# Statistics sums moved to the value products' bank, queries started one unit earlier, and the last item rearranged, in a four-layer decoder trunk

## The chip, the cores and the metric

The kernel runs on all 8 cores of one Trainium2 chip. Each core has half of one batch element's sequence (4096 tokens) and works alone. The metric is the device time of the slowest core in microseconds (us). PE is TensorE, DVE is VectorE, ACT is ScalarE, POOL is GpSimd, SP is SyncE; PEld is the weight load of TensorE.

## The reference, cut to what matters

```
for l in range(4):
    shift, scale, gate = split(c_act @ ada_w[l] + ada_b[l], 3)
    if l < 2:
        y = pool_mixer(modulate(rmsnorm(x, norm_g[l]), shift, scale), ...)
    else:
        if l == 2:
            kb, vb = shared_kv_blocks(x, ...)          # one K/V for layers 2 and 3
        h = modulate(rmsnorm(x, norm_g[l]), shift, scale)
        q, z = split(h @ w_in, 2)
        p = exp(q k + pos_bias) / (sum + exp(sink))     # window of 128, blocks of 128
        y = ((p @ v) * silu(z)) @ w_out
    x = x + gate * y
return rmsnorm(x, final_g)
```

Width 1024, 16 heads of 64 in two K/V groups, c (the condition) one vector for each batch element.

## The kernel before

Layers 0 and 1 (phase A) fill the first 1590 us or so and are not touched. Phase B is layers 2 and 3. It is cut into 16 items of 512 tokens: items 0 to 7 are layer 2, items 8 to 15 are layer 3 on the same tokens. There is no scheduler: each engine has its order written out by hand (`pe_b`, `scalar_b`, `vector_b`, `sync_b`), and every instruction waits for named events. Where this text says middle items, it means items 1 to 7; late items are 8 to 14; the last item is 15.

An item consists of these pieces of work, each 128 output rows wide where it is a projection (8 matmuls over the 1024 inputs, one PSUM bank):

- `h` (8 chunks, DVE, `dve_bh`): the normed and scaled input, written to `h2` (tile hb). It needs `rs`, the inverse norm: ACT squares the input (`act_bsq`, tile xsq), DVE adds the squares to 2 chunks (`dve_badd`), PE sums them over the partitions with a matrix of ones (`pe_bstats`, pq<-xsq,ones), and ACT takes a logarithm and an exponential (`act_brs`, rs).
- `q` (8 projections, `pe_q`, pq<-hb,wq; evicted by `act_q`) and the gate `z` (8 projections, `pe_bz`, pq<-hb,wz; evicted with a Silu by `act_bz`, tile z). In items 0 to 7 the keys and values of the item too (`pe_kv`; its input is normed by `dve_nk` and written by `act_hk`).
- 8 units of attention, u = 4 blocks x 2 K/V groups. Unit u: scores (`pe_scores`, ps<-kd), exponential (`act_exp`, tile P, two halves), times the bias table (`dve_pT`), value product (`pe_pv`, pv<-vx,P), division by the sum (`dve_post`: den, reciprocal, otm), transposition (`pe_tr`, pv<-identb,otm), product with the gate (`dve_bm`, tile m).
- the output projection (8 projections, `pe_out`, pq<-m,wo) and the residual (`dve_bres`, xb/stg<-pq,mods). For items 8 to 15 a last norm (`act_fsq`, `dve_badd`, `pe_bstats` with key ("f", n), `act_brs`) and `dve_y`, and the store of y.

These pieces overlap by one item: while the units of item n run, PE fills in the output projections of item n-1 (units 0 to 3) and the queries of item n+1 (units 4 to 7); at the end of the item come the gate products of item n+1. Scores of unit 0 of item n+1 stand ahead of the last gate product.

PSUM: `pq[2]` and `pq[3]` are two banks that all projections and the statistics take in turn (`b_bank`): whoever wants a bank waits until the reader of its last but one user is done. `pv` is a pair of banks for the value products, the transposed result lies in the same pair, so value product u+1 waits for `dve_bm` of u. `ps` holds the scores of one unit in two halves.

`xn` is a single buffer of the item's input, `sp_n` loads it (2048 KB), and `xr01`/`xr2` hold the residual in three halves of 1024 KB. All of SP's DMAs go through one queue in program order.

Of the kernel before, what the change touches and what calls it, by code (L numbers as in the profile page):

```python
# [53 lines left out]
class Engine:  # L54
# [49 lines left out]
    def reciprocal(self, *a, **k):  # L104
# [9 lines left out]
          "d_c0 d_c1 d_c2 d_c3 d_n d_r0 d_r1 d_r2 d_q0 d_q1 d_q2 d_bq d_bz d_bo d_kv d_eb d_xk").split()  # L114
# [50 lines left out]
def build_nc():  # L165
# [38 lines left out]
    with contextlib.ExitStack() as st:  # L204
# [803 lines left out]
        def xrh(q):  # L1008

            return xr2[:, :] if q % 3 == 2 else xr01[:, q % 3, :]  # L1010

        def stat_bank(key):

            return pb[0] if key in (-1, 0) else pq[banks[("st", key)]]
# [51 lines left out]
        def pe_out(pe, n, c):  # L1066
            b = b_bank(pe, ("bo", n, c), ("v_res", ("b", n, c)))
            pe.wait_ge("d_bo", bl(n))
            pe.wait_ge("v_bm", (n, 7))
            for k in range(8):  # L1070
                ins = pe.matmul(b[:, :], lhsT=wo2[:, k * 1024 + c * 128:k * 1024 + (c + 1) * 128], rhs=zv(m2, n, k),
                                start=(k == 0), stop=(k == 7))
            ins.then_inc("p_bo", (n, c))
# [30 lines left out]
        def pe_bstats(pe, key, T=512):  # L1104
# [11 lines left out]
            ins.then_inc("p_stat", ("b", key))  # L1116

# [17 lines left out]
        def pe_b(pe):  # L1135
# [19 lines left out]
            for n in range(16):  # L1155
                for u in range(8):
                    if u == 0:
                        if n > 0:
                            pe_out(pe, n - 1, 0)
                            pe_out(pe, n - 1, 1)  # L1160
                        pe_scores(pe, n, 1)
                        if n > 0:
                            pe_out(pe, n - 1, 2)
                        pe_pv(pe, n, 0)
                        if 0 < n < 8:

                            pe_bstats(pe, n + 1)
                        continue
                    if u < 7:
                        pe_scores(pe, n, u + 1)  # L1170
                    if u in (1, 4):
                        pe_tr(pe, n, u - 1)
                    if u == 4 and n == 7:
                        pe_bbias(pe, 3, 0)
                    if u < 4 and n > 0:
# [14 lines left out]
                if n == 7:  # L1190
                    pe_bbias(pe, 3, 1)
                if n < 15:
                    for c in range(8):
# [5 lines left out]
                if n == 15:  # L1199
                    for c in range(8):  # L1200
                        pe_out(pe, 15, c)
                    pe_bstats(pe, ("f", 15))
# [6 lines left out]
        def act_bsq(act, n, which=(0, 2, 4, 6)):  # L1209
# [8 lines left out]
            act.wait_ge("d_n", n)  # L1218
# [9 lines left out]
            for c in which:  # L1228
                act.activation(out=sq2[:, c * 512:(c + 2) * 512], in_=xn[:, c * 512:(c + 2) * 512],
# [75 lines left out]
        def scalar_b(act):  # L1305
# [19 lines left out]
            for n in range(16):  # L1325
                for u in range(8):
# [3 lines left out]
                    if u > 4 and n < 15:  # L1330
                        act_q(act, n + 1, 2 * (u - 5) + 1)
                    if u < 7:
                        act_exp(act, n, u + 1, 1)
                    if u == 0 and 0 < n < 8:
                        act_brs(act, n + 1)
                    if u >= 4 and n < 15:
                        act_q(act, n + 1, 2 * (u - 4))
                    if n > 8 and 1 <= u <= 4:
                        act_fsq(act, n - 1, 2 * (u - 1))
                    if n > 8 and u == 6:  # L1340
                        act_brs(act, ("f", n - 1))
                    if n < 7 and u >= 5:
                        for c in range(3 * (u - 5), min(8, 3 * (u - 4))):
                            act_hk(act, n + 1, c)
                if n < 15:
                    act_q(act, n + 1, 7)
                if n < 7:
                    act_k(act, n + 1)
                if n < 15:
                    for c in range(8):  # L1350
# [7 lines left out]
                    if 7 <= n < 14:  # L1358
                        act_brs(act, n + 2)
            for c in range(0, 8, 2):  # L1360
# [117 lines left out]
        H_EARLY = ((0, 1), (2, 3), (4, 5), (6, 7), (), (), (), ())  # L1478
        H_LATE = ((), (0, 1), (2, 3, 4), (5, 6, 7), (), (), (), ())

        def vector_b(dve):
# [7 lines left out]
            for n in range(16):  # L1489
                for u in range(8):  # L1490
                    if u in (1, 4):
                        dve_bm(dve, n, u - 1)
                    if u == 4 and n == 7:
                        dve_bbias(dve, 3, 0)
                    if n > 0:
                        for c in ((0, 1, 2), (3,), (5,), (7,))[u] if u < 4 else ():
                            dve_bres(dve, n - 1, c)
# [3 lines left out]
                    if u not in (0, 3, 7):  # L1501
# [3 lines left out]
                    if n < 15:  # L1505
                        for c in (H_LATE if 0 < n < 8 else H_EARLY)[u]:
# [6 lines left out]
                    if u in (6, 7) and n > 8:  # L1513
                        for c in range(4 * (u - 6), 4 * (u - 6) + 4):
                            dve_y(dve, n - 1, c)
                dve_bm(dve, n, 7)
                if n < 7:
                    dve_kv(dve, n + 1)
                if n == 7:
                    dve_bbias(dve, 3, 1)  # L1520
# [6 lines left out]
            dve_badd(dve, ("f", 15))  # L1527
# [25 lines left out]
        def sp_n(sp, n):  # L1553
# [5 lines left out]
            else:  # L1559
                sp.wait_ge("v_h", ("b", n - 1, 7))  # L1560
                sp.wait_ge("a_sq", ("b", n - 1, 6))
                if n - 1 < 8:
# [203 lines left out]
```

## Time and profile before

| | us |
|---|---|
| median of 3 runs | 2719.97 |
| lowest and highest run | 2694.97, 3079.83 |
| profiled execution, own time | 2690.58 |
| its span, slowest core (4) | 2688.9 |
| spans of the 8 cores | 2668.2 to 2688.9 |

The span is the time from the first to the last instruction of the slowest core. The own time of the profiled execution is 1.7 us longer. All positions below are microseconds from the start of the span.

### The profile page before, as it was taken

The page shows a single profiled execution, that of the slowest core. Times are in us where ns is not written, and L with a number is a line of the kernel's source. Part 1 is how long each engine was busy: PE and PEld are TensorE (multiplying, and loading weights), DVE is VectorE, ACT ScalarE, POOL GpSimd, SP SyncE. Part 2 cuts the span into 40 slices and gives each one's busy share as a digit, 9 for nine tenths or more (in the row PEclk, how much of TensorE's full clock was granted, in tenths as well). Part 3 has the DMA queues.
Part 4 walks back from the last instruction along what each step waited for, and adds up shares of the span by engine and source line. Part 5 has one row for each costly group of instructions (what it writes and reads, how often), then busy time and mean ns, then how long its engine had stood idle before and what let it go on. Part 6 is the DMA issues. An engine that isn't in the chain of part 4 may idle for free.

```text
span 2688.9 us, 42071 instructions; the slowest of 8 cores (2668.2 to 2688.9 us)
## 1 busy us (share of the span) xinstructions
PE 2441.1 (91%) x14246; PEld 1158.4 (43%) x14246; DVE 1623.9 (60%) x3398; ACT 1172.7 (44%) x1577; POOL 46.2 (2%) x86
## 2 busy tenths in 40 slices
PE   3999999999998999999999978888888888888885
PEld 1554444444445444444444434444444443343342
DVE  3838656766435766687666625655565455555666
ACT  2424322443243432234322545555555455555552
POOL 0100000000000000000000000000000000000000
PEclk7999999999999999999999989999999999999997
DMA  9845445442235454445432331222223232222212
GB/s 243 138 135 134 121 115 109 107 114 87 69 122 175 95 139 124 138 109 149 136 122 80 121 141 63 95 95 95 94 95 151 86 126 95 95 95 95 94 63 79
DMA packets 48622, 304.97 MB, mean 113 GB/s; under 512 B 6240, under 2 KB 6240, under 8 KB 27232
## 3 DMA queue, kind: packets, MB, share of 16 engines
q1 hardware_dynamic: 39312, 232.56, 24.4%
q0 software_dynamic: 9104, 69.74, 13.5%
q8 instruction: 121, 1.98, 0.3%
q14 instruction: 85, 0.70, 0.1%
HBM read 276.32 MB, written 95.68 MB: 138 GB/s over the span
## 4 chain that ended last, share of the span: by engine, by line
PE 61%; DVE 16%; issue 9%; DMA 7%; ACT 4%; SPq 1%; DVEq 1%; ACTq 0%; POOLq 0%
PE pb L72 40%; PE pq L72 18%; DMA stg<-adaT 5%; DVE xb L102 3%; DVE hb L102 3%; DVE sS L99 2%; PE pv L72 2%; DVE P L93 2%; ACT L78 2%; DVE stg L102 1%; DMA wz<-adaT 1%; ACT P L78 1%; DMA xs_d<-xb 1%; PE ps L72 1%; DVE m L93 1%
## 5 line engine op out<-in xcount | busy, mean ns | idle before, releaser
L72 PE MATMUL pb<-hb,wu 128*128 128x512 bf16 (+2 forms) x2304 | 479.4, 365 | 27.9 <-DVE hb L102 23.1
L72 PE MATMUL pb<-hb,wz 128*128 128x512 bf16 (+2 forms) x2304 | 471.9, 363 | 3.7 <-DVE bias_sb L90 3.7
L72 PE MATMUL pb<-mb,wo 128*128 128x512 bf16 (+1 forms) x2176 | 456.5, 371 | 0.5 <-DVE mb L93 0.3
L78 ACT ACTIVATE zb<-pb,bias_sb 128x512 bf16<-128x512 f32 (+2 forms) x288 | 178.1, 653 | 580.4 <-PE pb L72 524.8
L78 ACT ACTIVATE P<-ps 128x1024 bf16<-128x1024 f32 x256 | 250.4, 1022 | 229.1 <-PE ps L72 228.9
L72 PEld LDWEIGHTS pb<-hb,wu 128*128 128x128 bf16 x2304 | 219.6, 99 | 278.1 <-issue 40.7
L72 PEld LDWEIGHTS pb<-hb,wz 128*128 128x128 bf16 x2304 | 217.0, 98 | 246.2 <-issue 7.1
L72 PEld LDWEIGHTS pb<-mb,wo 128*128 128x128 bf16 x2176 | 209.0, 98 | 245.3 <-issue 6.6
L78 ACT ACTIVATE ub<-pb,asw 128x512 f32<-128x512 f32 (+2 forms) x288 | 187.2, 655 | 287.5 <-PE pb L72 255.9
L72 PE MATMUL pq<-m,wo 128*128 128x512 bf16 x1024 | 258.1, 402 | 45.1 <-ACT rs L78 34.2
L72 PE MATMUL pq<-hb,wq 128*128 128x512 bf16 x1024 | 249.2, 382 | 9.7 <-DVE hb L102 9.4
L99 DVE TENSOR_TENSOR_SCAN sS<-ub,cs 128x512 f32<-128x512 f32 x192 | 246.3, 1283 | 16.5 <-ACT ub L78 12.1
L102 DVE SCALAR_TENSOR_TENSOR xb<-pb,mods,xb 128x512 f32<-128x512 f32 (+2 forms) x144 | 101.4, 708 | 234.4 <-PE pb L72 234.2
L72 PE MATMUL pq<-hb,wz 128*128 128x512 bf16 x1024 | 230.2, 380 | 11.4 <-ACT z L78 11.4
L93 DVE TENSOR_TENSOR xsq<-xsq 128x2048 bf16<-128x2048 bf16 (+3 forms) x86 | 78.9, 917 | 225.6 <-ACT xsq L78 221.1
L93 DVE TENSOR_TENSOR P<-P,E 128x1024 bf16<-128x1024 bf16 x256 | 165.9, 684 | 61.8 <-ACT P L78 61.8
L102 DVE SCALAR_TENSOR_TENSOR hb<-xb,gs,rs 128x512 bf16<-128x512 f32 (+2 forms) x272 | 180.1, 723 | 1.7 <-ACT rs L78 1.6
L78 ACT ACTIVATE xsq<-xb 128x1024 bf16<-128x1024 f32 (+2 forms) x158 | 155.5, 1018 | 48.9 <-DVE xb L102 21.0
L72 PEld LDWEIGHTS pq<-m,wo 128*128 128x128 bf16 x1024 | 98.1, 102 | 177.9 <-issue 90.4
L93 DVE TENSOR_TENSOR mb<-mb,zb 128x512 bf16<-128x512 bf16 (+1 forms) x272 | 102.2, 410 | 106.3 <-ACT zb L78 105.7
L102 DVE SCALAR_TENSOR_TENSOR stg<-stg,cb 128x1024 f32<-128x1024 f32 x96 | 116.3, 1219 | 69.0 <-DMA stg<-adaT 68.9
L72 PEld LDWEIGHTS pq<-hb,wz 128*128 128x128 bf16 x1024 | 97.5, 98 | 136.2 <-issue 26.3
(113 smaller groups left out, 1946.8 us busy)
## 6 DMA issues: line engine op xcount, KB each, us to landing
stg<-adaT SPq DMA_DIRECT2D x96, 512.0 KB, 4.2
xs_d<-xb SPq DMA_DIRECT2D x43, 1024.0 KB, 4.6
xb<-xs_d SPq DMA_DIRECT2D x38, 1024.0 KB, 7.1
xb<-xs_d SPq DMA_DIRECT2D x16, 2048.0 KB, 8.2
xb<-xf SPq DMA_DIRECT2D x16, 1024.0 KB, 7.9
y<-xb SPq DMA_DIRECT2D x11, 1024.0 KB, 3.9
stg<-xs_d SPq DMA_DIRECT2D x10, 1024.0 KB, 7.3
wz<-adaT SPq DMA_DIRECT2D x16, 512.0 KB, 23.8
```

Of the source, the lines that this page charges most:

```text
L72: return Issued(self, self.eng and self.eng.matmul(*a, **k))
L78: return Issued(self, self.eng and self.eng.activation(*a, **k))
L93: return Issued(self, self.eng and self.eng.tensor_tensor(*a, **k))
L99: return Issued(self, self.eng and self.eng.tensor_tensor_scan(*a, **k))
L102: return Issued(self, self.eng and self.eng.scalar_tensor_tensor(*a, **k))
```

## The change

Statistics sums for the input norm (items 1 to 15) go to the bank `pv`, in the last gate products of the item before, for middle items as for late ones; the two halves of `xn` are loaded separately and squared during gate products 1 to 4; the `h` chunks are made two in each of units 0 to 3, in units 0 and 3 ahead of the division; the first query product stands behind the value product of unit 3, so the eighth is done before unit 7's value product, and the first gate product stands behind that. Output projection 3 is cut into two halves of 4 matmuls around unit 0's transposition. In the last item each unit has one output projection of item 14, in two halves; the last norm of item 14 comes after the units; the squares of item 15 are summed by PE over 8 chunks (`pe_fsum`) without DVE's additions; the second half of item 15's residual has its own place in `xn`, and the last store is cut into four.

```
+            if isinstance(key, tuple) and key[1] < 15:
+                return pq[banks[("st", key)]]
+            return pb[0] if key in (-1, 0) else pv
...
+            elif isinstance(key, tuple):
+                b = b_bank(pe, ("st", key), ("a_rs", ("b", key, 0)))
             else:
-                b = b_bank(pe, ("st", key), ("a_rs", ("b", key, 0)))
+                b = pv
+                free_bank(pe, "pv")
+                reader["pv"] = [("a_rs", ("b", key, 0))]
...
+        def pe_fsum(pe, c):
+            if c == 0:
+                free_bank(pe, "pv")
+            pe.wait_ge("a_sq", ("b", ("f", 15), c))
+            for i in (c, c + 1):
+                ins = pe.matmul(pv[:, 0:512], lhsT=ones[:], rhs=sq2[:, i * 512:(i + 1) * 512], start=(i == 0), stop=(i == 7))
+            if c == 6:
+                ins.then_inc("p_stat", ("b", ("f", 15)))
...
+                pe_pv(pe, n, 0)
+                if n > 0:
+                    pe_out(pe, n - 1, 3, 0, 4)
+                pe_scores(pe, n, 2)
+                pe_tr(pe, n, 0)
+                if n > 0:
+                    pe_out(pe, n - 1, 3, 4, 8)
...
                     if u >= 4 and n < 15:
-                        pe_q(pe, n + 1, 2 * (u - 4))
+                        pe_q(pe, n + 1, 2 * u - 7)
                     pe_pv(pe, n, u)
...
-                    if u >= 4 and n < 15:
-                        pe_q(pe, n + 1, 2 * (u - 4) + 1)
-                    if u != 3:
-                        pe_tr(pe, n, u)
+                    if 3 <= u < 7 and n < 15:
+                        pe_q(pe, n + 1, 2 * u - 6)
+                    if u == 7 and n < 15:
+                        pe_bz(pe, n + 1, 0)
+                    pe_tr(pe, n, u)
...
+            pe_scores(pe, 15, 1)
+            for u in range(8):
+                pe_out(pe, 14, u, 0, 4)
+                pe_pv(pe, 15, u)
+                pe_out(pe, 14, u, 4, 8)
+                if u < 6:
+                    pe_scores(pe, 15, u + 2)
+                pe_tr(pe, 15, u)
+            pe_bstats(pe, ("f", 14))
+            for c in range(8):
+                pe_out(pe, 15, c)
+                if c in (4, 6):
+                    pe_fsum(pe, c - 4)
+            pe_fsum(pe, 4)
+            pe_fsum(pe, 6)
...
-                        if n < 7 and c >= 4:
-                            act_bsq(act, n + 2, (2 * (c - 4),))
-                        if 7 <= n < 14 and 1 <= c <= 4:
+                        if n < 14 and 1 <= c <= 4:
                             act_bsq(act, n + 2, (2 * (c - 1),))
                     act_exp(act, n + 1, 0, 0)
                     act_exp(act, n + 1, 0, 1)
-                    if 7 <= n < 14:
+                    if n < 14:
                         act_brs(act, n + 2)
...
+            for u in range(8):
+                dve_post(dve, 15, u)
+                if u < 7:
+                    dve_pT(dve, 15, u + 1)
+                dve_bm(dve, 15, u)
+                dve_bres(dve, 14, u)
+            dve_badd(dve, ("f", 14))
             for c in range(8):
                 dve_bres(dve, 15, c)
+                if c > 2:
+                    dve_y(dve, 14, c - 3)
...
+            for hf in range(2):
+                if 0 < n <= 8:
+                    sp.wait_ge("a_hk", (n - 1, 4 * hf + 3))
+                sp.dma_start(out=xn[:, hf * 2048:(hf + 1) * 2048],
+                             in_=xs_d[n % 8][:, hf * 2048:(hf + 1) * 2048]).then_inc("d_n%d" % hf, n, 16)
```

PE, the end of item 13 and the start of item 14, before (pq<-xsq,ones is the statistics sum, ps the scores, m,wo the output projections):

```order
L72 MATMUL pq<-hb,wz 128x512 x56
L72 MATMUL ps<-hb,kd 128x512 x4
L72 MATMUL pq<-xsq,ones 128x512 x2
L72 MATMUL pq<-hb,wz 128x512 x8
L72 MATMUL pq<-m,wo 128x512 x16
L72 MATMUL ps<-hb,kd 128x512 x4
L72 MATMUL pq<-m,wo 128x512 x8
L72 MATMUL pv<-vx,P 128x96 x16
L72 MATMUL ps<-hb,kd 128x512 x4
L75 MATMUL pv<-identb,otm 128x128 x4
```

The same place now, from unit 7's value product on:

```order
L72 MATMUL pv<-vx,P 128x96 x16
L72 MATMUL pq<-hb,wz 128x512 x8
L75 MATMUL pv<-identb,otm 128x128 x4
L72 MATMUL pq<-hb,wz 128x512 x48
L72 MATMUL ps<-hb,kd 128x512 x4
L72 MATMUL pv<-xsq,ones 128x512 x2
L72 MATMUL pq<-hb,wz 128x512 x8
L72 MATMUL pq<-m,wo 128x512 x16
L72 MATMUL ps<-hb,kd 128x512 x4
L72 MATMUL pq<-m,wo 128x512 x8
L72 MATMUL pv<-vx,P 128x96 x16
L72 MATMUL pq<-m,wo 128x512 x4
```

The sum has left the pair of banks pq for pv, one of the eight gate products stands ahead of the transposition, and half an output projection stands behind the first value product.

DVE, units 2 and 3 of item 14, before (hb<-xb,gs,rs are the `h` chunks, xb<-pq,mods,xb the residual, den and otm the division):

```order
L93 TENSOR_TENSOR m<-pv,z 128x4x128
L102 SCALAR_TENSOR_TENSOR xb<-pq,mods,xb 128x512
L102 SCALAR_TENSOR_TENSOR hb<-xb,gs,rs 128x512 x2
L102 SCALAR_TENSOR_TENSOR xb<-pq,mods,xb 128x512
L93 TENSOR_TENSOR den<-pv,esink 128x8
L105 RECIPROCAL den<-den 128x8
L93 TENSOR_TENSOR otm<-pv,den 128x512
L93 TENSOR_TENSOR P<-P,E 128x1024 x2
L102 SCALAR_TENSOR_TENSOR hb<-xb,gs,rs 128x512 x2
```

and now:

```order
L93 TENSOR_TENSOR m<-pv,z 128x4x128
L102 SCALAR_TENSOR_TENSOR xb<-pq,mods,xb 128x512
L102 SCALAR_TENSOR_TENSOR hb<-xb,gs,rs 128x512 x4
L102 SCALAR_TENSOR_TENSOR xb<-pq,mods,xb 128x512
L93 TENSOR_TENSOR den<-pv,esink 128x8
L105 RECIPROCAL den<-den 128x8
L93 TENSOR_TENSOR otm<-pv,den 128x512
```

All four `h` chunks of units 2 and 3 now stand ahead of unit 3's division.

PE, the end of the program, before (from unit 7 of item 15):

```order
L72 MATMUL pv<-vx,P 128x96 x16
L75 MATMUL pv<-identb,otm 128x128 x4
L72 MATMUL pq<-m,wo 128x512 x64
L72 MATMUL pq<-xsq,ones 128x512 x2
```

and now:

```order
L72 MATMUL pq<-m,wo 128x512 x4
L72 MATMUL pv<-vx,P 128x96 x16
L72 MATMUL pq<-m,wo 128x512 x4
L75 MATMUL pv<-identb,otm 128x128 x4
L72 MATMUL pq<-xsq,ones 128x512 x2
L72 MATMUL pq<-m,wo 128x512 x40
L72 MATMUL pv<-xsq,ones 128x512 x2
L72 MATMUL pq<-m,wo 128x512 x16
L72 MATMUL pv<-xsq,ones 128x512 x2
L72 MATMUL pq<-m,wo 128x512 x8
L72 MATMUL pv<-xsq,ones 128x512 x4
```

Item 14's last sum now stands between the units and item 15's output projections, and item 15's sum is spread behind them.

## Rows read from the trace of the kernel before

**Rows 1.** The page's busy time of each engine, share of the span, instructions.
```profile
PE 2441.1 (91%) x14246; PEld 1158.4 (43%) x14246; DVE 1623.9 (60%) x3398; ACT 1172.7 (44%) x1577; POOL 46.2 (2%) x86
```
**Rows 2.** Stretches: us; PE, PEld, DVE, ACT, POOL busy; granted clock; DMA share; GB/s.
```profile
1657.09:2131.45 474.36, 424.82 (x3072) 208.51 (x3072) 279.67 (x538) 271.49 (x343) 1.06 (x2) 0.98 0.27 103
2131.45:2607.98 476.53, 407.20 (x2716) 189.74 (x2716) 275.97 (x521) 261.44 (x312) 0.53 (x1) 0.97 0.25 93
2607.98:2688.90 80.92, 49.82 (x333) 24.21 (x332) 46.88 (x84) 28.70 (x31) 0.00 (x0) 0.80 0.17 66
```
**Rows 3.** Waits of PE, 1657 to 2608: us in total, times, longest.
```profile
PE pq L72 <- ACT rs L78: 34.2, 7, 5.0
```
**Rows 4.** Timeline, start of a late item: start, us, engine; idle before in brackets.
```profile
2268.40 1.89 PE L72 MATMUL pq<-hb,wz 128*128 128x512 bf16 x8
2271.09 1.28 ACT L78 ACT_TABLE_LOAD   x1
2272.39 1.94 ACT L78 ACTIVATE P<-ps 128x1024 bf16<-128x1024 f32 x2
2274.21 0.69 ACT L78 ACTIVATE rs<-pq,epsb 128x512 f32<-128x512 f32 x1
2275.15 5.14 PE L72 MATMUL pq<-m,wo 128*128 128x512 bf16 x16 [4.86 <-ACT rs L78]
```
**Rows 5.** Timeline, start of item 15, which has no statistics sum.
```profile
2608.52 1.90 PE L72 MATMUL pq<-hb,wz 128*128 128x512 bf16 x8
2616.06 1.89 PE L72 MATMUL pq<-m,wo 128*128 128x512 bf16 x8 [1.07 <-DVE xb L102]
2617.78 0.84 PE L72 MATMUL pv<-vx,P 128*128 128x96 bf16 x16
2620.21 0.38 PE L75 MATMUL pv<-identb,otm 128*128 128x128 bf16 x4 [1.05 <-DVE otm L93]
2621.18 0.42 DVE L93 TENSOR_TENSOR m<-pv,z 128x512 bf16<-128x512 bf16 x1
```
**Rows 6.** Timeline of a middle item, units 0 to 4.
```profile
1928.88 1.90 PE L72 MATMUL pq<-hb,wz 128*128 128x512 bf16 x8
1937.37 3.35 PE L72 MATMUL pq<-m,wo 128*128 128x512 bf16 x8 [1.07 <-DVE stg L102]
1945.20 0.85 PE L72 MATMUL pv<-vx,P 128*128 128x96 bf16 x16
1954.95 2.07 DVE L102 SCALAR_TENSOR_TENSOR hb<-xb,gs,rs 128x512 bf16<-128x512 f32 x3
1959.00 0.38 PE L75 MATMUL pv<-identb,otm 128*128 128x128 bf16 x4 [2.03 <-DVE otm L93]
1962.63 0.84 PE L72 MATMUL pv<-vx,P 128*128 128x96 bf16 x16
```
**Rows 7.** Timeline: value product 4 of a late item; value product 7 of a middle item and what follows.
```profile
2304.39 0.84 PE L72 MATMUL pv<-vx,P 128*128 128x96 bf16 x16
1909.14 0.85 PE L72 MATMUL pv<-vx,P 128*128 128x96 bf16 x16
1911.38 0.80 SPq L81 DMA_DIRECT2D xb<-xs_d  x2
1919.62 8.79 PE L72 MATMUL pq<-hb,wz 128*128 128x512 bf16 x40 [0.54 <-ACT z L78]
```
**Rows 8.** Timeline, end of the program.
```profile
2656.72 15.86 PE L72 MATMUL pq<-m,wo 128*128 128x512 bf16 x64 [2.40 <-DVE m L93]
2672.69 0.75 DVE L102 SCALAR_TENSOR_TENSOR xb<-pq,mods,xb 128x512 f32<-128x512 f32 x1 [0.97 <-PE pq L72]
2679.18 5.39 DVE L102 SCALAR_TENSOR_TENSOR xb<-xb,vecs_sb,rsf 128x512 f32<-128x512 f32 x8 [2.47 <-ACT rsf L78]
```
**Rows 9.** DMA issues: KB each, median us to landing; first in phase B, then whole span.
```profile
xb<-xs_d SPq DMA_DIRECT2D x22, 1024.0 KB, 7.0
wz<-adaT SPq DMA_DIRECT2D x16, 512.0 KB, 23.8
```

More of the change, by code:

```diff
@@ L1008, in xrh @@
         def xrh(q):
+            if q == 31:
+                return xn[:, 0:2048]
             return xr2[:, :] if q % 3 == 2 else xr01[:, q % 3, :]
         def stat_bank(key):
[L1014 removed]
+            if isinstance(key, tuple) and key[1] < 15:
+                return pq[banks[("st", key)]]
+            return pb[0] if key in (-1, 0) else pv
         def hkv(n, c):
@@ L1064, in pe_tr, with pe_out @@
             ins.then_inc("p_t", (n, u))
-        def pe_out(pe, n, c):
-            b = b_bank(pe, ("bo", n, c), ("v_res", ("b", n, c)))
+        def pe_out(pe, n, c, k0=0, k1=8):
+            if k0 == 0:
+                b = b_bank(pe, ("bo", n, c), ("v_res", ("b", n, c)))
+            else:
+                b = pq[banks[("bo", n, c)]]
             pe.wait_ge("d_bo", bl(n))
             pe.wait_ge("v_bm", (n, 7))
-            for k in range(8):
+            for k in range(k0, k1):
                 ins = pe.matmul(b[:, :], lhsT=wo2[:, k * 1024 + c * 128:k * 1024 + (c + 1) * 128], rhs=zv(m2, n, k),
                                 start=(k == 0), stop=(k == 7))
-            ins.then_inc("p_bo", (n, c))
+            if k1 == 8:
+                ins.then_inc("p_bo", (n, c))
         def pe_q(pe, n, c):
@@ L1349, in scalar_b @@
                 if n < 15:
-                    for c in range(8):
+                    for c in range(1, 8):
                         act_bz(act, n + 1, c)
-                        if n < 7 and c >= 4:
-                            act_bsq(act, n + 2, (2 * (c - 4),))
-                        if 7 <= n < 14 and 1 <= c <= 4:
+                        if n < 14 and 1 <= c <= 4:
                             act_bsq(act, n + 2, (2 * (c - 1),))
@@ L1488, in vector_b @@
             dve_pT(dve, 0, 0)
-            for n in range(16):
+            for n in range(15):
                 for u in range(8):
-                    if u in (1, 4):
-                        dve_bm(dve, n, u - 1)
+                    if u == 1:
+                        dve_bm(dve, n, 0)
                     if u == 4 and n == 7:
                         dve_bbias(dve, 3, 0)
-                    if n > 0:
-                        for c in ((0, 1, 2), (3,), (5,), (7,))[u] if u < 4 else ():
-                            dve_bres(dve, n - 1, c)
+                    if n > 0 and u == 0:
+                        dve_bres(dve, n - 1, 0)
+                        dve_bres(dve, n - 1, 1)
+                    if n < 15 and u in (0, 3):
+                        for c in H_UNIT[u]:
+                            dve_bh(dve, n + 1, c)
+                    if n > 0 and u < 4:
+                        dve_bres(dve, n - 1, (2, 3, 5, 7)[u])
                     dve_post(dve, n, u)
@@ L1500, in vector_b @@
                         dve_pT(dve, n, u + 1)
-                    if u not in (0, 3, 7):
+                    if u not in (0, 7):
                         dve_bm(dve, n, u)
@@ L1504, in vector_b @@
                         dve_bres(dve, n - 1, 2 * u + 2)
-                    if n < 15:
-                        for c in (H_LATE if 0 < n < 8 else H_EARLY)[u]:
+                    if n < 15 and u in (1, 2):
+                        for c in H_UNIT[u]:
                             dve_bh(dve, n + 1, c)
@@ L1524, in vector_b @@
                     dve_pT(dve, n + 1, 0)
+            for u in range(8):
[5 more added lines that the diff above has]
+            dve_badd(dve, ("f", 14))
             for c in range(8):
                 dve_bres(dve, 15, c)
-            dve_badd(dve, ("f", 15))
+                if c > 2:
+                    dve_y(dve, 14, c - 3)
+            for c in range(5, 8):
+                dve_y(dve, 14, c)
             for c in range(8):
@@ L1610, in sync_b @@
                     sp_q(sp, 2 * (n - 1) + 1)
+                if 8 < n < 15:
                     sp_r(sp, 2 * n + 1)
-            sp_q(sp, 30)
-            sp_q(sp, 31)
-            for i in range(3):
-                sp.wait_ge("d_q%d" % i, {0: 30, 1: 31, 2: 29}[i])
+            for i in range(4):
+                q = 30 + i // 2
+                sp.wait_ge("v_y", (15, 2 * i + 1))
+                sp.dma_start(out=y[7][:, i * 1024:(i + 1) * 1024],
+                             in_=xrh(q)[:, (i % 2) * 1024:(i % 2 + 1) * 1024]).then_inc("d_q%d" % (q % 3), (15, i), 16)
+            sp.wait_ge("d_q0", (15, 1))
+            sp.wait_ge("d_q1", (15, 3))
+            sp.wait_ge("d_q2", 29)
         def tensor_program(pe):
```

78 lines of the change are left out of this document (35 added, 43 removed).

## The prediction

> **What bounds the kernel now.** I read the page first: PE is busy 91% of the span [rows 1]. Then the busy time by stretch, since the change touches phase B alone. Seven middle items take 474.36 us, 67.8 each, of which PE is busy 424.82; seven late items take 476.53, 68.1 each, PE busy 407.20 [rows 2]. So PE is the bound, and what can be won is its idle time: 7.1 us in a middle item, 9.9 in a late one, besides time at the lower clock. Of the last 80.92 us PE is busy only 49.82, at a granted clock of 0.80 [rows 2]. Third, PE's waits: 34.2 us in 7 waits for ACT's rs, one in each late item [rows 3]. Fourth, the timeline around those waits. In a late item the last gate product starts at 2268.40. ACT loads its table at 2271.09, does the two exponentials of unit 0 from 2272.39, then the logarithm from 2274.21, which reads the statistics bank. The first output projection wants that bank, so it starts at 2275.15, 4.86 us late [rows 4]. It then shows 16 matmuls in 5.14 us, where 16 took 3.62 in the last item: half of them at 1.2 GHz in place of 2.4 GHz, 1.5 us lost.
>
> I count positions from S, the start of the last gate product (2268.40 late, 1928.88 middle, 2608.52 last item), and one product of 8 matmuls as 1.73 us (16 in 3.46, start to start).
>
> **Late items, part by part.** Before, value product 4 starts at S+35.99 (2304.39 - 2268.40, [rows 4, 7]), with one query product done. After the change nothing in the start of the item waits for the logarithm: it ends at S+6.5, and `pv` is first wanted by value product 0. Item 15 shows such a start without a statistics sum [rows 5]: output projection 2 at S+7.54 after a wait of 1.07 for DVE's residual, value product 0 at S+9.26, transposition at S+11.69, gate multiplication done at S+13.08. Two `h` chunks now stand between residuals 1 and 2; DVE waits there for projection 2 anyway (residual 1 ends near S+8.0, residual 2 can start near S+9.5, the chunks take 1.4), so I cost them at nothing; uncovered they would cost 1.4. Half of projection 3 and scores 2 fit between value product 0 and the transposition; the other half ends before the multiplication does. So value product 1 starts at S+13.25, with 0.17 for the semaphore.
>
> From there a middle item shows 17.43 us to value product 4 (1945.20 to 1962.63) with a wait of 2.03 for the division of unit 3 [rows 6]. Query product 0 goes into that wait, in front of transposition 3. But DVE now has four `h` chunks in front of that division instead of three (3 take 2.07, so 0.68 more): transposition 3 moves from +13.80 to +14.48. Behind it come scores 5 (0.84 with its gap) and query product 1 (1.74): value product 4 at +17.06, that is S+30.31, now with two query products done. The query product itself is covered: 2.03 of wait, 0.6 of scores moved behind and 0.68 of longer wait hold its 1.73 and the delay of its last input.
>
> Saving by then: 35.99 - 30.31 = 5.68. The product done ahead saves 1.73 at the end of the item, where the first gate product takes its place behind value product 7. The gap of 0.54 in front of the third gate product [rows 7], which is ACT's table load plus first Silu, goes too, because a transposition and a product now stand between. 5.68 + 1.73 + 0.54 = 7.95; seven items 7 x 7.9 = 55.
>
> Here a rule of the Trainium skill speaks against this start ("ScalarE: Activation LUTs", What ACT_TABLE_LOAD costs): a switch of table costs the load, about 1283 ns, and a drain of about 1380 ns. Here the load shows 1.28, and the exponential starts 1.30 behind the load's start [rows 4]; so no second part shows, the trace disagrees with the drain, and I take 1.30.
>
> **Middle items.** Value product 4 stands at S+33.75 before (1962.63 - 1928.88, [rows 6]); 33.75 - 30.31 = 3.44. The product ahead gives 1.73, the gap 0.54. Against that, the statistics sum stands in front of S now, 0.5, and the value projection of `pe_kv` waits for the first gate's Silu, by the same 1.30 of table and 0.7 of Silu about 0.4. Sum 3.44 + 1.73 + 0.54 - 0.9 = 4.8. This item lost 1.5 to the lower clock (8 matmuls in 3.35 against 1.89, [rows 5, 6]); of the seven, four show that, three do not and gain 3.3. 4 x 4.8 + 3 x 3.3 = 29; I take 28. It needs the second half of `xn` in time. Before, the whole load went out at 1911.38 and the third gate product started 8.24 later [rows 7]. Now the second half goes out at the same event, and its first square comes behind the eviction of the fourth gate product: 8.24 - 2.0 + 3.46 + 0.9 = 10.6 us. A load of 1024 KB takes 7.0 [rows 9]; slack 3.6.
>
> **Item 0** has no output projections; it gains the product ahead, less the 0.5 of extra chunk and sum order: 2.
>
> **Last item.** The scores of unit 1 stand in front now, and PE waits for the exponentials to S+6.1 without work, so I expect 1.5 of lower clock. Value product 0 at S+7.3. A unit then goes round the chain value product, division, transposition, multiplication: 2621.60 - 2617.78 = 3.82 [rows 5], with 0.17 makes 4.0, of which PE works 3.2. Unit 7's value product at S+35.3, its multiplication done at S+38.4, residual 7 of item 14 at 39.1, its square at 40.3, DVE's two additions 2.1, sum 0.75: item 15's projections start at S+43.4. Before: 2656.72 - 2608.52 = 48.2 [rows 5, 8], 4.8 saved. The two sums among the projections cost 0.9. From the last residual to the start of `dve_y` there were 6.5 us (2672.69 to 2679.18, [rows 8]); two additions go, but the new logarithm overwrites `rsf` and waits for four `dve_y` of item 14, 2.7 us, which leaves 5.2. The last store is 512 KB instead of 1024: 4.3 us from the last `dve_y` to the end of the span, now between 2 and 4.3, I take 3.6. 4.8 - 0.9 + 1.3 + 0.7 - 1.5 = 4.4; I take 4.
>
> **Sum.** 55 + 28 + 2 + 4 = 89. Against it: a start with gaps of 0.4 and 1.07 kept the full clock in item 15, but gaps of little more lost it in four of seven middle items. I put 4 of 14 starts at 1.5 each, 6. Net 83: 2690.58 - 83 = 2607.6, forecast 2608. That is on the scale of the profiled execution; the lowest run shown is 0.2% above it, the median 1.1%. On the median's scale it would be 2637.
>
> **Rivals.**
> 1. The clock. All 14 starts lose 1.5 instead of four, 15 us, and the units of item 15 run at 1.2 GHz, half a us longer each, 5. For it: the four middle items. Against: starts without it, among them item 15's. 2608 + 20 = 2628.
> 2. DVE takes over. It is busy 279.67 of 474.36 [rows 2], but the units are a chain through it. If the two `h` chunks of unit 0 are not covered, 1.4 x 14 = 20: 2628. Against: the gap in front of residual 2 above.
> 3. The load of `xn` in halves comes late (the other side). Place: middle items, ACT's third square, with the Silus behind it in order, and PE's gate products waiting for their banks. Late by 4 us beyond the slack takes the middle items' 28: 2636. From 3.6 + 7.0 + 83/7 = 22.5 us to landing on, the kernel is slower than before. Rows 9 have a load of 23.8, though in phase A and of another kind: (23.8 - 10.6) x 7 = 92, 2608 + 92 = 2700. Against: 7.0 median for just this form.
> 4. The start is bound by ACT's table load, which I have as 1.30. If the exponentials come 1.4 later than rows 4 show, every start moves: 1.4 x 14 = 20, 2628. The skill's rule above would do just that. No row speaks for it.
>
> **How the numbers follow.** Forecast 0.62 with a range of its own from 2585 to 2632; rival 1 0.15, rival 2 0.11, rival 3 0.10 (of it 0.03 slower than before), rival 4 0.02. About 2% is what a measurement of this kernel can tell from no change: 2637 on this scale. The forecast and rival 4 lie on the faster side, rivals 1 and 2, which may come together, for 0.16 of their 0.26, rival 3 for 0.02: faster 0.82, same 0.16, slower 0.02. The range goes from 2580 (gaps that I count as left go too: about 2 us an item) to 2660 (rivals 1 and 2 together are 2648, with a run a little above the profiled one).
>
> **What would show it.** Right: no wait of PE for rs at the start of late items, output projection 2 at S+7.5, value product 1 at S+13.3, value product 4 at S+30.3 in both kinds of item; late items 60.2 us, middle items 64; transposition 3 still waiting about 1.5 us for the division; item 15's projections at S+43. Wrong: gate products waiting for ACT's Silu behind a square (rival 3), `pv` waiting for rs, 8 matmuls in 3.4 us in most starts (rival 1), transposition 0 past S+12.5 (rival 2). The forecast falls if late items stay over 64 us.

## The result and the profile after

The profiled execution of the changed kernel takes 2605.59 us (span 2603.8, slowest core 2), against 2690.58 before. The ratio of the kernels is 0.9629, with a 95% interval from 0.9519 to 0.974. The median of the runs is 2732.77 us over four after and 2793.72 over four before; two of the four after, 2854.17 and 2973.68, were executions in which one die ran at a lower granted clock (0.82 to 0.89, against 0.98 on the other), and the ratios, here and in the table of the experiments, leave such executions out. The other two are 2605.59 and 2611.37, and a fifth execution, outside the median, took 2604.31.

The page's busy line, as [rows 1]; then the three stretches in the columns of [rows 2]. Like those of [rows 2] they are cut up to 1 us ahead of S, so they differ a little from the differences of S further down:

```profile
PE 2418.0 (93%) x14252; PEld 1152.1 (44%) x14252; DVE 1621.0 (62%) x3396; ACT 1170.5 (45%) x1577; POOL 46.2 (2%) x86
```
```profile
1656.78:2104.93 448.15, 416.69 (x3070) 204.72 (x3071) 278.34 (x536) 268.67 (x341) 1.06 (x2) 0.99 0.29 109
2104.93:2526.63 421.70, 392.11 (x2714) 186.77 (x2714) 274.72 (x520) 259.55 (x313) 0.53 (x1) 1.00 0.28 104
2526.63:2603.80 77.17, 49.91 (x338) 22.32 (x334) 45.01 (x82) 29.09 (x31) 0.00 (x0) 0.87 0.19 76
```

Middle items went from 474.36 to 448.15 and late items from 476.53 to 421.70. PE's busy time fell with them, by 8.1 and 15.1, though it has the same matmuls to do but for two records in each stretch; the granted clock is 0.99 and 1.00 where it was 0.98 and 0.97. PE's waits over items 1 to 14 have no line for rs any more, where [rows 3] had 34.2:

```profile
PE pv L75 <- DVE otm L93: 31.0, 60, 1.5
PE pq L72 <- DVE xb L102: 9.6, 9, 1.1
PE ps L72 <- ACT P L78: 5.7, 14, 0.4
```

The start of a late item, to be held against [rows 4] (start, us, engine; idle before in brackets):

```profile
2406.40 1.89 PE L72 MATMUL pq<-hb,wz 128*128 128x512 bf16 x8
2408.13 3.62 PE L72 MATMUL pq<-m,wo 128*128 128x512 bf16 x16
...
2409.09 1.28 ACT L78 ACT_TABLE_LOAD   x1
2410.39 1.94 ACT L78 ACTIVATE P<-ps 128x1024 bf16<-128x1024 f32 x2
...
2412.21 0.69 ACT L78 ACTIVATE rs<-pv,epsb 128x512 f32<-128x512 f32 x1
...
2412.47 0.39 PE L72 MATMUL ps<-q,kd 64*128 64x512 bf16 x2 [0.40 <-ACT P L78]
...
2413.93 1.89 PE L72 MATMUL pq<-m,wo 128*128 128x512 bf16 x8 [1.07 <-DVE xb L102]
2414.36 1.41 DVE L102 SCALAR_TENSOR_TENSOR hb<-xb,gs,rs 128x512 bf16<-128x512 f32 x2
2415.65 0.84 PE L72 MATMUL pv<-vx,P 128*128 128x96 bf16 x16
2415.93 0.75 DVE L102 SCALAR_TENSOR_TENSOR xb<-pq,mods,xb 128x512 f32<-128x512 f32 x1 [0.16 <-PE pq L72]
```

The logarithm still ends at S+6.5, but output projections 0 and 1 are done by then. PE stands 0.40 and 1.07 us, and every row shows full clock (8 matmuls in 1.89). The two `h` chunks in front of the third residual are covered: that residual waits 0.16 for PE and for nothing else.

The middle item has the same start now. Its value product 1 stands at S+13.33, and units 3 and 4 answer to [rows 6]: the first query product, the wait of transposition 3, and value product 4 at S+30.39:

```profile
1911.72 1.89 PE L72 MATMUL pq<-hb,wz 128*128 128x512 bf16 x8
...
1925.05 0.85 PE L72 MATMUL pv<-vx,P 128*128 128x96 bf16 x16 [0.40 <-DVE m L93]
...
1936.12 1.94 PE L72 MATMUL pq<-hb,wq 128*128 128x512 bf16 x8
1939.52 0.38 PE L75 MATMUL pv<-identb,otm 128*128 128x128 bf16 x4 [1.46 <-DVE otm L93]
...
1942.11 0.84 PE L72 MATMUL pv<-vx,P 128*128 128x96 bf16 x16
```

The last item, start and end ([rows 5, 8]):

```profile
2532.07 0.39 PE L72 MATMUL ps<-q,kd 64*128 64x512 bf16 x2 [3.27 <-ACT P L78]
...
2533.52 1.89 PE L72 MATMUL pq<-m,wo 128*128 128x512 bf16 x4
2535.21 1.19 PE L72 MATMUL pv<-vx,P 128*128 128x96 bf16 x16
...
2571.83 1.01 PE L72 MATMUL pq<-xsq,ones 128*128 128x512 bf16 x2 [4.73 <-DVE xsq L93]
2572.64 10.90 PE L72 MATMUL pq<-m,wo 128*128 128x512 bf16 x40
```

The half output projection ahead of value product 0 ran at the lower clock (4 matmuls in 1.89), and the item waits 3.27 us for the exponentials at its start and 4.73 for DVE's additions behind its units.

### The profile page after: what moved, and what is told of

The parts are those of the page before. It is cut to its first block, busy times and chain, and to the rows that moved or that the text cites. A ratio compares the mean times of both kernels' runs of the same rounds, so it can differ in the third digit from the quotient of the medians.

```text
span 2603.8 us, 42127 instructions; the slowest of 8 cores (2578.4 to 2603.8 us)
## 1 busy us (share of the span) xinstructions
PE 2418.0 (93%) x14252; PEld 1152.1 (44%) x14252; DVE 1621.0 (62%) x3396; ACT 1170.5 (45%) x1577; POOL 46.2 (2%) x86
## 4 chain that ended last, share of the span: by engine, by line
PE 60%; DVE 18%; issue 9%; DMA 7%; ACT 4%; DVEq 1%; SPq 1%; ACTq 0%; POOLq 0%
PE pb L72 41%; PE pq L72 15%; DMA stg<-adaT 4%; DVE xb L102 3%; DVE sS L99 3%; DVE hb L102 2%; PE pv L72 2%; DVE P L93 2%; DVE stg L102 2%; DMA xs_d<-xb 1%; DMA wz<-adaT 1%; ACT L78 1%; ACT P L78 1%; DVE m L93 1%; PE ps L72 1%
## 5 line engine op out<-in xcount | busy, mean ns | idle before, releaser
L72 PE MATMUL pq<-m,wo 128*128 128x512 bf16 x1024 | 245.7, 383 | 14.9 <-DVE xb L102 9.6
L72 PE MATMUL pq<-hb,wq 128*128 128x512 bf16 x1024 | 243.9, 382 | 1.5 <-ACT hb L78 1.2
```

The source lines that it names most:

```text
L72: return Issued(self, self.eng and self.eng.matmul(*a, **k))
```

## The experiments

Each kernel is the changed one with one part undone or one thing altered; e2_query and f2_last have two moves in one edit, and f4_all combines three edits. S of item 0 on the slowest core stands anywhere between 1589.7 and 1611.9 us with no edit ahead of it, so the profiles are compared from there to the end of the span. Each column is a difference of row starts in the kernel's own profile; middle and late are means over seven items. What is lost by undoing the parts (69.7, 44.2, 2.7 and 31.1 us from S(0)) adds up to more than the whole gain of 86.5, since a part undone also disturbs what is left. The halves of output projection 3 and the places of the `h` chunks in late items were not undone alone.

| kernel | median (lowest to highest), us | ratio to before, 95% interval | S(0) | S(0) to end | middle | late | S(15) to end |
|---|---|---|---|---|---|---|---|
| before | (above) | 1 | 1593.24 | 1095.7 | 67.8 | 68.0 | 80.4 |
| changed | (above) | 0.9629 [0.9519, 0.974] | 1594.56 | 1009.2 | 64.0 | 60.2 | 76.9 |
| e1_bank | 2675.86 (2668.21 to 2677.37) | 0.99 [0.9864, 0.9936] | 1595.85 | 1078.9 | 68.6 | 65.5 | 77.5 |
| e2_query | 2649.6 (2645.45 to 2651.71) | 0.9806 [0.9757, 0.9855] | 1594.40 | 1053.4 | 66.7 | 63.5 | 76.5 |
| e3_last | 2607.76 (2604.61 to 2614.76) | 0.9657 [0.9615, 0.9699] | 1594.57 | 1011.9 | 63.9 | 60.2 | 81.1 |
| e4_mid | 2631.68 (2626.87 to 2634.78) | 0.974 [0.97, 0.9781] | 1590.70 | 1040.3 | 68.6 | 60.2 | 76.5 |
| e5_load | 2617.94 (2614.63 to 2626.56) | 0.9681 [0.9646, 0.9715] | 1600.19 | 1012.8 | 64.7 | 60.2 | 76.9 |
| g1_square | 2699.57 (2621.68 to 2947.96) | - | 1599.52 | 1028.5 | 65.7 | 61.4 | 76.8 |
| f1_scores | 2686.75 (2590.54 to 2877.73) | 0.9617 [0.9558, 0.9676] | 1611.94 | 1000.0 | 63.4 | 59.6 | 76.5 |
| f2_last | 2603.23 (2595.52 to 2673.16) | 0.9621 [0.9573, 0.9669] | 1589.68 | 1003.9 | 64.1 | 60.2 | 71.2 |
| f5_first | 2598.95 (2586.71 to 2661.87) | 0.9619 [0.9566, 0.9673] | 1591.44 | 993.6 | 63.1 | 59.2 | 75.8 |
| f4_all | 2578.57 (2569.44 to 2855.89) | 0.9523 [0.9494, 0.9553] | 1595.30 | 979.9 | 62.5 | 58.5 | 71.3 |

**e1_bank: the sums back in the pair of banks pq.**

```
-                b = pv
-                free_bank(pe, "pv")
-                reader["pv"] = [("a_rs", ("b", key, 0))]
+                b = b_bank(pe, ("st", key), ("a_rs", ("b", key, 0)))
```

> The changed kernel with one thing undone: the sums for the input norm go to the pair of banks of the projections again (middle and late items alike); order of all else as changed. Theory (the bank was the wait): the first output projection waits for the logarithm again, S+6.75 in place of S+1.73, 16 matmuls at half clock; value product 0 near S+14.1 in place of S+9.26; 4.9 us in each of 14 items, 68 us, profiled execution near 2674 and no faster than 2% from before. Rival (the order of queries and gate products brought the gain, the bank would have been hidden): within 25 us of the changed kernel's 2605.6.

Measured 2675.86, and the wait is back, now in all 14 items, since the middle ones have their sum in that place too. Behind it the clock is lost in part (16 matmuls in 4.98 where the changed kernel has 3.62), and value product 0 stands at S+13.9 or later in all 14:

```profile
PE pq L72 <- ACT rs L78: 68.3, 14, 5.0
...
1870.12 4.98 PE L72 MATMUL pq<-m,wo 128*128 128x512 bf16 x16 [4.86 <-ACT rs L78]
```

From S(0) it is 69.7 us longer: the choice of the bank carries most of what the late items won (5.3 of 7.8 us an item), and without it the new place of the middle items' sum is worth less than nothing (68.6 against 67.8 before).

**e2_query: queries and first gate product back at their old places.**

```
-                        pe_q(pe, n + 1, 2 * u - 7)
+                        pe_q(pe, n + 1, 2 * u - 8)
...
-                    if 3 <= u < 7 and n < 15:
-                        pe_q(pe, n + 1, 2 * u - 6)
+                    if u >= 4 and n < 15:
+                        pe_q(pe, n + 1, 2 * u - 7)
...
-                    if u == 7 and n < 15:
-                        pe_bz(pe, n + 1, 0)
```

> The changed kernel with one thing undone: query products two by two in units 4 to 7 and the first gate product behind the last transposition, as before the change. Theory (unit 3's wait for the division holds one product): position of value product 4 unchanged near S+30.3, one product more at the end of the item and the gap of 0.54 for the Silu back, 2.2 us in each of 15 items, 33 us: near 2639. Rival (DVE is what sets the pace of the units, so a product more or less beside it costs nothing): under 10 us, near 2610.

Measured 2649.6, 10 more than expected. The prediction had the wait of unit 3's division as cover for the query product; without the product the wait is 3.23, and in more than half of the items (7 of 13 on this core, 68 of 104 on all eight, item 7 left out) the query products behind it come at the lower clock:

```profile
1688.11 0.38 PE L75 MATMUL pv<-identb,otm 128*128 128x128 bf16 x4 [3.23 <-DVE otm L93]
...
1689.35 3.19 PE L72 MATMUL pq<-hb,wq 128*128 128x512 bf16 x7 [0.32 <-issue]
```

Value product 4 then stands near S+32.0 instead of S+30.4. So the work put into the wait pays twice: once for its own length, once for the clock. How much of the 44.2 us is due to the queries and how much to the first gate product is not shown, as both went back together.

**e3_last: the last item as before.** The same on ACT, DVE and SP.

```
-            for n in range(15):
+            for n in range(16):
...
-                if c in (4, 6):
-                    pe_fsum(pe, c - 4)
-            pe_fsum(pe, 4)
-            pe_fsum(pe, 6)
+            pe_bstats(pe, ("f", 15))
```

> The changed kernel with the last item (15) and the end of the program as before the change: two output projections a unit in units 0 to 3, squares of item 15 added by DVE, residual and last store in halves of 1024 KB. Theory: only the stretch behind the last S changes, from 76.9 back to about 80, so 3 to 3.5 us slower than the changed kernel, near 2609. Rival (the last item's rearrangement brought nothing, the 3.5 us come from the start of the item and its bank): the stretch stays within 1 us of 76.9.

Measured 2607.76, near the 2609 expected. The runs' intervals don't separate that from the changed kernel, but the positions do: the last stretch is 81.1 instead of 76.9, and on the eight cores 81.0 to 81.9 instead of 76.7 to 77.5. The rearrangement is worth some 4 us.

**e4_mid: the middle items' statistics as before.**

```
+                if 0 < n < 8:
+                    pe_bstats(pe, n + 1)
...
-                        if n < 14 and 1 <= c <= 4:
+                        if n < 7 and c >= 4:
+                            act_bsq(act, n + 2, (2 * (c - 4),))
+                        if 7 <= n < 14 and 1 <= c <= 4:
...
+        H_LATE = ((), (0, 1), (2, 3, 4), (5, 6, 7))
```

> The changed kernel with the statistics of the middle items as before the change: squares during gate products 4 to 7, sum in unit 0 in the projections' banks, logarithm in unit 0, h chunks in units 1 to 3. Theory: the start of a middle item loses the exponentials to the squares again (ACT's table load about 1 us later), value product 1 moves from S+13.3 to about S+16, with some starts at half clock 1.5 more: 2.5 to 4 us in each of 7 items, 18 to 28, near 2626. Rival (the middle items gained by the query order alone): within 5 us of the changed kernel.

Measured 2631.68, 26 over the profiled execution of the changed kernel, and late items untouched at 60.2; by the profile 31 from S(0). That is the whole gain of the middle items and a little more. The new place of the query product meets the old place of the `h` chunks: six stand behind unit 2, and the query product waits for its last inputs one by one (0.29 us each in the rows below). From value product 1 to value product 4 such an item takes about 20 us, where the changed kernel takes 17.06 with the same products.

```profile
1884.13 4.05 DVE L102 SCALAR_TENSOR_TENSOR hb<-xb,gs,rs 128x512 bf16<-128x512 f32 x6
...
1887.01 0.38 PE L72 MATMUL pq<-hb,wq 128*128 128x512 bf16 x1 [0.29 <-DVE hb L102]
1887.67 0.38 PE L72 MATMUL pq<-hb,wq 128*128 128x512 bf16 x1 [0.29 <-DVE hb L102]
```

**e5_load: both halves of the input's load wait for the last `h` chunk of the keys.**

```
-                    sp.wait_ge("a_hk", (n - 1, 4 * hf + 3))
+                    sp.wait_ge("a_hk", (n - 1, 7))
```

> The changed kernel with one wait altered: both halves of the load of the input wait for the last chunk of the keys' input in middle items, so the first half goes out as late as the second does. Tests the slack that I gave the second half (3.6 us with a load of 7.0). Theory (two halves in a row from one point take longer than one, so the second half comes some 1.5 us or more past its slack): the last gate products wait for Silu behind a late square, up to 10 us over seven middle items, near 2612. Rival (the slack is wider than worked out, and the load is hidden): 0 to 2 us, near 2606, middle items still 63.6.

Periods of five of the middle items stay at 63.6, so there the load is hidden even in its late form. One item loses 4.2 us (68.0 against 63.8): item 6, where POOL loads a weight matrix of the next layer (2048 KB) beside it and the first half takes 10.6 us from issue to its first square. The loads themselves take longer there, as the issues of item 5 (first line) and item 6 show (KB each, median us to landing):

```profile
xb<-xs_d SPq DMA_DIRECT2D x3, 1024.0 KB, 7.1
...
wq<-bqs POOLq DMA_DIRECT2D x1, 2048.0 KB, 10.7
xb<-xs_d SPq DMA_DIRECT2D x2, 1024.0 KB, 11.5
```
```profile
2026.45 0.53 POOL L81 DMA_DIRECT2D wq<-bqs  x1 [469.23 <-PE pq L72]
...
2027.93 0.97 SPq L81 DMA_DIRECT2D xb<-xs_d  x2
...
2038.50 1.06 ACT L78 ACTIVATE xsq<-xb 128x1024 bf16<-128x1024 f32 x1 [3.50 <-DMA xb<-xs_d]
...
2040.27 7.03 PE L72 MATMUL pq<-hb,wz 128*128 128x512 bf16 x24 [2.61 <-ACT z L78]
```

So the late load of rival 3 is a real mechanism, with the chain that the prediction gave it; in the changed kernel it shows on the slowest core as one wait of 0.31 us at a square of item 6 and 0.2 us of period, and on core 7, which is as long, as a wait of 1.55 and 1.5 us of period. The theory's 10 us and the rival's 0 to 2 both missed: the price is 4 us on this core, in one place (that item takes 65.8 to 68.9 us on the eight cores). That POOL's load is the cause is argued from items 5 and 6; no run takes that load away. The rest of the 12 us between the median and 2605.59 isn't in these items (S(0) alone is 5.6 later in this profile).

**g1_square: a redundant square between the last Silu and the table load.** The kernel before had its last square there in middle items; the changed kernel has none.

```
+                    if n < 14:
+                        act.wait_ge("p_stat", ("b", n + 2))
+                        act.activation(out=sq2[:, 3072:4096], in_=xn[:, 3072:4096], func=AF.Square)
                     act_exp(act, n + 1, 0, 0)
```

> The changed kernel with one redundant square (1.05 us on ACT, the same values once more into the squares' tile) between the last Silu and the table load, in front of the exponentials of items 2 to 15: the place where the kernel before had its last square. Theory (the starts of the kernel before lost the clock because that square held the exponentials back, so that PE stood for 0.76 + 0.52 + 1.07 us; the changed kernel stands for 0.40 + 1.07 and keeps it): the gaps of before come back, output projection 2 shows 8 matmuls in 3.3 us instead of 1.89 in at least four of the starts of items 2 to 14, value product 0 at S+11.7 there and at S+10.2 elsewhere, against S+9.25: 13 x 0.9 and at least 4 x 1.5, 18 to 32 us more, near 2630. Rival (the clock depends on what the engine did in the item before, or on the other cores, and not on this gap): 12 us more by the shift alone, value product 0 at S+10.2 in all starts, near 2617.

The gaps of before came back, and with them some starts at the lower clock:

```profile
1990.66 0.39 PE L72 MATMUL ps<-hb,kd 64*128 64x512 bf16 x2 [0.75 <-ACT P L78]
1991.58 0.39 PE L72 MATMUL ps<-hb,kd 64*128 64x512 bf16 x2 [0.52 <-ACT P L78]
1993.04 3.36 PE L72 MATMUL pq<-m,wo 128*128 128x512 bf16 x8 [1.07 <-DVE xb L102]
```

It was three of 14 starts on the slowest core; the two lowest runs, 2621.68 and 2629.86, stand 16 and 24 us over the changed kernel's 2605.59, 13 of them for the shift of 0.93 in 14 starts. Counted on all eight cores by the place of value product 0 (past S+11 means half of the clock in front of it), it was 23 of 112; in the changed kernel none of 112; in the middle items of before 42 of 56; in those of e4_mid 35 of 56. The theory is right that the 0.9 us of longer standing is enough for some starts to lose the clock, and its count of at least four was one too high on that core. Why the same gap loses the clock in one start of five here and in two to three of four in the other two kernels stays open; both have other waits further up in the item.

**f1_scores: scores 5 in front of transposition 3.**

```
-                    if 2 <= u < 7:
+                    if 2 <= u < 7 and u != 4:
...
+                    if u == 3:
+                        pe_scores(pe, n, 5)
```

> The changed kernel with one move: the scores of unit 5 stand in front of transposition 3 instead of behind it. Theory (transposition 3 waits 1.46 us for the division with nothing in front, and 0.6 to 0.8 us of scores fit into that wait): value product 4 at S+29.7 instead of S+30.4, 0.7 us an item over 15 items, about 10 us, near 2595 where the changed kernel has 2605.6. Rival (unit 3's exponential or the division is what ends last, and the wait only gets shorter without anything behind it coming earlier): same within 3 us, value product 4 stays at S+30.4.

The wait falls from 1.46 to 0.92, value product 4 stands at S+29.75, and most periods are 0.6 to 0.7 shorter: 9.2 us from S(0), as the theory has it. The ratio doesn't separate this kernel from the changed one, the positions in the profile do.

```profile
1952.61 0.60 PE L72 MATMUL ps<-q,kd 64*128 64x512 bf16 x4
1954.14 0.38 PE L75 MATMUL pv<-identb,otm 128*128 128x128 bf16 x4 [0.92 <-DVE otm L93]
```

**f2_last: the last item's two waits.** Output projection 0 in front of scores 1, the sum of item 14 in `pv` behind item 15's second output projection.

```
+            pe_out(pe, 14, 0)
...
-            pe_bstats(pe, ("f", 14))
...
+                if c == 1:
+                    pe_bstats(pe, ("f", 14))
```

> The changed kernel with the last item alone altered: output projection 0 of item 14 stands ahead of the scores of unit 1 (into the wait of 3.3 us for the exponential), and the sum of the squares of item 14 goes to the bank pv behind item 15's second output projection (out of the wait of 4.7 us). Theory (PE's empty waits are what the last stretch of 77 us costs): 3 to 4 us from the second wait and 1 to 2 from the first, the stretch from S(15) to the end 71 to 73, near 2600. Rival (the stretch ends by DVE: additions, residuals of item 15 and dve_y in order): less than 2 us.

The last stretch is 71.2 instead of 76.9 (69.5 to 69.7 on the other seven cores), as expected, but it comes from the second wait (item 15's projections at S+40.8 instead of S+45.7). The first edit moved value product 0 from S+8.3 to S+6.9 and by value product 2 only 0.1 of that was left.

**f5_first: value product 0 in front of output projection 2**, whose residual goes behind the bias product of unit 1.

```
-                if n > 0:
-                    pe_out(pe, n - 1, 2)
...
+                    pe_out(pe, n - 1, 2)
...
-                        dve_bres(dve, n - 1, (2, 3, 5, 7)[u])
+                        for c in ((), (2, 3), (5,), (7,))[u]:
+                            dve_bres(dve, n - 1, c)
```

> The changed kernel with the third edit of the combined version alone: value product 0 in front of output projection 2, the residual of projection 2 behind the bias product of unit 1 on DVE. Theory: value product 1 at S+12.35 and all behind it 1.0 earlier, 15 us over 15 items, near 2591, so that the three edits add up (9 + 6 + 15 = 30 against the 29 of the combined version). Rival (part of the combined version's gain is one edit making room for the other): under 8 us, near 2598.

Value product 1 at S+12.33, most periods 1.0 shorter, 15.6 us from S(0): the theory's 15, where the rival had under 8.

**f4_all: the three edits together.**

> The two edits above (scores 5 ahead of transposition 3; last item) and a third: value product 0 stands ahead of output projection 2, with the residual of projection 2 behind the bias product of unit 1 on DVE. Theory (the start of an item is bound by output projection 2's wait for a bank, 1.07 us in each item, with value product 0 behind it): value product 1 at S+12.5 instead of S+13.3, 0.8 us an item, 12 us on top of 10 and 5: near 2578. Rival (DVE's order binds the start: the residual moved to unit 1 holds back the gate product there): value product 1 earlier, value product 2 not, near 2590.

2578.57, the fastest kernel of the case: 29.3 us from S(0), where the three alone give 9.2 + 5.3 + 15.6 = 30.1. Its PE waits over items 1 to 14 no longer contain the 1.07 us at output projection 2:

```profile
PE pv L75 <- DVE otm L93: 20.3, 47, 0.9
PE pv L72 <- DVE P L93: 5.7, 14, 0.4
PE ps L72 <- ACT P L78: 5.7, 14, 0.4
```

## Why the prediction was right and where it was wrong

**Where it was wrong: the scale of the median.** The step is in "How the numbers follow": "the median 1.1%" above the profiled execution, "on the median's scale it would be 2637", and an upper end of the range at "rivals 1 and 2 together are 2648, with a run a little above the profiled one". The median of the four runs is 2732.77, outside 2580 to 2660. The working took the time of the profiled execution as the time of a run and put the median 1.1% above it, though one of the three runs shown stood at 3079.83, 14% above it. What the runs showed in its place: two of the four after took 2854.17 and 2973.68, 10% and 14% above the profiled 2605.59, and so the median is 4.9% above it. Of the 30 timed runs of the kernel before, 7 lie above 2800 and the other 23 at or below 2719.97, so the median of a handful of runs can stand far from the profile, and the range had no room for that. Why an execution comes out long stays open.

Against the profiled execution the sum stands, and its mechanism with it: 83 predicted, 85.0 measured (2690.58 to 2605.59). That the two are so close is partly luck. The four terms of the kernel came to 86.4 where 89 was worked out, the 6 held back for the clock were not needed, and 1.3 were lost ahead of S(0).

**The terms of the sum**, from S to S in the two profiles:

| term | predicted | measured | from |
|---|---|---|---|
| late items | 55 | 54.5 | 476.03 - 421.54 |
| middle items | 28 | 26.7 | 474.87 - 448.15 |
| item 0 | 2 | 1.7 | 64.38 - 62.65 |
| last item | 4 | 3.5 | 80.4 - 76.9 |
| reserve for the clock | -6 | 0 | no start of 14 at the lower clock (112 on eight cores) |
| ahead of S(0), phase A above all | not in the sum | -1.3 | S(0) 1593.24 to 1594.56 |

*Late items.* Output projection 2 was put at S+7.5 and stands at S+7.53; value product 1 at S+13.3 and S+13.33; value product 4 at S+30.3 and S+30.39; the period at 60.2 and 60.2. The 0.17 that the prediction put from the gate multiplication to the next value product is 0.25 in the trace, which is the 0.08 by which value product 1 is later than its 13.25. e1_bank shows that the bank is the cause of the early start, and e2_query that the new order of queries and gate products is worth 3.3 us of a late item. The table load is again 1.28 long, and the exponential stands 1.30 behind its start. The Trainium skill ("ScalarE: Activation LUTs", What ACT_TABLE_LOAD costs) adds a drain of about 1380 ns to each switch of table; by an estimate from that figure value product 1 would stand past S+14.6. No start shows that: the latest of the 112 has it at S+13.69.

*Middle items.* Six of them gain 3.0 to 5.3 each, as worked out (3.3 without the lower clock, 4.8 with it). The miss is item 7, counted as a middle item like the others: it gains 1.9 (68.11 to 66.19). It prepares the first item of the next layer: 64 small products make the bias of its queries, one query product waits 1.20 for an eviction that adds this bias, and then shows 3.57 for 8 matmuls, where the kernel before had no wait and 2.71. That is 2.1 of the 2.9 by which the item falls short of 4.8; where the rest went is not shown. Before, then after:

```profile
2096.45 2.71 PE L72 MATMUL pq<-hb,wq 128*128 128x512 bf16 x8
...
2067.83 1.83 PE L72 MATMUL pq<-shb,wq 128*128 128x1 bf16 x64
2070.86 3.57 PE L72 MATMUL pq<-hb,wq 128*128 128x512 bf16 x8 [1.20 <-ACT hb L78]
```

The 1.46 at transposition 3 is the wait that the prediction said would stay at 1.5, and f1_scores shows that it was still worth 9 us.

*The reserve.* Four of 14 starts at the lower clock was the count of middle items before. But their gap was longer than the one that the change leaves (0.76 and 0.52, shown below, and the 1.07 of [rows 6], against 0.40 and 1.07), because ACT had a square between the last Silu and the table load, which the change moves up. The diff said so, and the prediction read the gap from item 15, which kept the clock, and the count from the middle items, whose gap it wasn't. g1_square puts the square back and the losses return, though fewer.

```profile
1934.99 0.39 PE L72 MATMUL ps<-q,kd 64*128 64x512 bf16 x2 [0.76 <-ACT P L78]
1935.91 0.39 PE L72 MATMUL ps<-q,kd 64*128 64x512 bf16 x2 [0.52 <-ACT P L78]
```

*Last item.* The projections start at S+45.7, not S+43.4 (whose own terms, 40.3 + 2.1 + 0.75, make 43.15). Value product 0 is 1.0 late, since half an output projection in front of it runs at the lower clock, a price of 1.5 that was in the sum but not in the position; another 1.1 is lost in the seven steps from unit to unit, which take 4.07 to 4.42 where 4.0 was put (4.07 is 3.82 and the 0.25 named above). So the sum is off by less than the position. From there to the end it is 1.0 shorter than before, where 1.1 was worked out.

**The rivals.** Rival 1 (the clock): none of the 14 starts lost it, and item 15's value products behind the first take 0.84 to 0.85 us; refuted. Rival 2 (DVE): the third residual waits for PE, so the chunks are covered; refuted. Rival 3 (the load): its chain exists, e5_load brings it out in one item; its price in the changed kernel is 0.2 us on the slowest core and at most 1.5 on another. Rival 4 (the table): refuted above. That late items "stay over 64 us" did not happen.

## What to carry to other kernels

When a short sum shares a rotation of banks with the main products, its reader sets when the next product may start, and a bank of another user that is idle at that point takes that wait away. Look at a wait of PE as a place to put work as well as a loss: the product moved into the division's wait paid its own length and kept the clock. And before a sum made against one profiled execution is written down as a median, look at the spread of the runs: a range that holds the mechanism does not hold a median over few runs, one of which has already shown 14% more.

## What the runs showed of the hardware

A start in which PE stood 0.40 and 1.07 us kept 2.4 GHz in all of 112 cases; the same start with 0.75, 0.52 and 1.07 lost it for one product of 8 matmuls (3.36 instead of 1.89 us) in 23 of 112, and a wait of 3.23 us, in e2_query, in 68 of 104. In e5_load the first of three loads of 1024 KB on SP's queue, issued together, landed 4.8 to 5.2 us after its issue in item 5 and 9.7 to 11.3 us in item 6, where a load of 2048 KB on POOL's queue was under way (eight cores).
